# Head norms taken at ScalarE's eviction, forget sums as 12 rows, and later places for the last turns and the gate

## The edit

- ScalarE takes the sums of squares over 128 columns straight from PSUM for the forget queries, forget keys and memory queries (tiles 1, 2 and 3 of `in1b`), and evicts those tiles four slots later by 128 columns with the product of the head's and the row's inverse norm as the scale. VectorE's sum for the forget keys and ScalarE's two `row_squares` go; ScalarE has four roots at slots 16, 31, 39 and 47 in place of two.
- GpSimd multiplies only the memory keys, before the first level.
- The forget gates lie on 12 partitions, three copies of four. VectorE selects one bf16 part for each copy, ahead of the last scans of the gates, and TensorE adds the sums with two matmuls over 12 partitions in place of six over 4. The logits are issued a head at a time.
- Turns, maxima, exponentials and what follows move by a few slots, most of them later by one; the turns and logits of the forget attention move earlier. After the projection, ScalarE converts three halves of `wout` and evicts the last gate before it takes the turned forget rows; the turn of the memory rows stands one half later.

The diff, cut to its core:

```diff
-        fct = sb("fct", [4, 4, S], at=proj_at + 57600)
-        fc_parts = fct[:, 0:2].rearrange("p n s -> p (n s)").bitcast(BF16).rearrange("p (n s) -> p n s", s=S)
+        fct = sb("fct", [FOX_ROWS, 4, S], at=proj_at + 57600)
+        fc_parts = fct[:, 1].bitcast(BF16).rearrange("p (n s) -> p n s", s=S)
...
-        GA_COPIED, FOX_Z, GLA_MIN, FOX_MIN, GLA_SUMS, FOX_SUMS = 1, 2, 3, 4, 5, 6
+        GA_COPIED, FOX_Z, GLA_MIN, FOX_MIN, FOX_SUMS, GLA_SUMS = 1, 2, 3, 4, 5, 6
...
+            HEADS = {1: 0, 2: 8, 3: 24}
+
+            def head_columns(j, b, hh):
+
+                return columns(2 * ((seg["in1b"][2] + j) % 2) + b)[:, hh // 2, (hh % 2) * HD:(hh % 2 + 1) * HD]
+
+            def head_squares(j, b):
+
+                act.wait_ge(pe_half, seg["in1b"][1] + 8 * (j + 1))
+                if (j, b) == (1, 0):
+                    act.wait_ge(evicted, seg["in1b"][2] + 1)
+                for hh in range(4):
+                    y = HEADS[j] + 4 * b + hh
+                    ins = nc.scalar.activation(junk_q[:, 4 * b + hh], head_columns(j, b, hh), ACT.Square, scale=s_rstd[:, b:b + 1],
+                                               accum_out=s_hss[:, y:y + 1])
+                if b:
+                    ins.then_inc(hn["sq"], 1)
+
+            def head_evict(j, b):
+
+                act.wait_ge(hn["rstd"], 1 + j)
+                for hh in range(4):
+                    y = HEADS[j] + 4 * b + hh
+                    ins = nc.scalar.activation(proj1[:, b, (j + 1) * NT + hh * HD:(j + 1) * NT + (hh + 1) * HD], head_columns(j, b, hh),
+                                               ACT.Copy, scale=s_hrstd[:, y:y + 1])
+                if b:
+                    ins.then_inc(evicted, 1)
...
-                if n >= 20 and n % 8 == 4:
+                if n >= 20 and n % 8 == 4 and (n - 20) // 8 not in HEADS:
                     in1_evict((n - 20) // 8)
...
+                for j in HEADS:
+                    for b in range(SB):
+                        if n == 20 + 8 * j + b:
+                            head_squares(j, b)
+                        if n == 24 + 8 * j + b:
+                            head_evict(j, b)
+                if n == 16:
+                    root(1, s_hss[:, 16:24])
+                for j in HEADS:
+                    if n == 23 + 8 * j:
+                        root(1 + j, s_hss[:, HEADS[j]:HEADS[j] + 8])
...
-                if n == 32:
-                    act.wait_ge(evicted, seg["in1b"][2] + 2)
-                    row_squares(proj1[:, :, FQ:FQ + 512], s_hss[:, 0:8])
+                if n == 43:
+                    head_rows(1, qt1, gain2_t[:, G_FQ:G_FQ + 1])
...
-                if n == 41:
-                    root(1, s_hss[:, 0:24])
-                if n == 49:
-                    root(2, s_hss[:, 24:32])
...
                 gla_sparse(n)
+            some("wout", 0, 2)
+            in1_evict(10)
+            some("wout", 2, 3)
             out_hi(8)
-            some("wout", 0, 3)
-            in1_evict(10)
             some("wout", 3, 6)
             out_hi(12)
...
-            normed = (proj1[:, :, FQ:FQ + 512], proj1[:, :, FK:FK + 512], mkv[:, :, 0:512], proj1[:, :, MQ:MQ + 512])
-
-            def normed_rows(m):
-
-                pool.wait_ge(hn["rstd"], m + 1)
-                for n in range(2 * m, 2 * m + 2):
-                    for b in range(SB):
-                        rows_ = normed[n][:, b].rearrange("p (h d) -> p h d", d=HD)
-                        ins = G.tensor_tensor(rows_, rows_, s_hrstd[:, 8 * n + 4 * b:8 * n + 4 * b + 4].unsqueeze(2).to_broadcast([P, 4, HD]),
-                                              ALU.mult)
+            def normed_keys():
+
+                pool.wait_ge(hn["rstd"], 1)
+                for b in range(SB):
+                    rows_ = mkv[:, b, 0:512].rearrange("p (h d) -> p h d", d=HD)
+                    ins = G.tensor_tensor(rows_, rows_, s_hrstd[:, 16 + 4 * b:20 + 4 * b].unsqueeze(2).to_broadcast([P, 4, HD]), ALU.mult)
                 ins.then_inc(hn["rows"], 1)
...
+            normed_keys()
...
-                if l in (0, 2):
-                    normed_rows(l // 2)
...
-            def head_norm_end(m, c):
+            def head_norm_end(m, c, rows_):
 
                 dve.wait_ge(hn["std"], m)
-                V.reciprocal(s_hrstd[:, c], s_hss[:, c]).then_inc(hn["rstd"], 1)
+                if not rows_:
+                    V.reciprocal(s_hrstd[:, c:c + 8], s_hss[:, c:c + 8]).then_inc(hn["rstd"], 1)
+                    return
+                link(V.reciprocal(s_hrstd[:, c:c + 8], s_hss[:, c:c + 8]))
+                both = s_hrstd[:, c:c + 8].rearrange("p (b h) -> p b h", b=SB)
+                V.tensor_tensor(both, both, s_rstd[:, 0:SB].unsqueeze(2).to_broadcast([P, SB, 4]), ALU.mult).then_inc(hn["rstd"], 1)
...
-                if n == 34:
-                    dve.wait_ge(gla["logs"], 2)
-                    link(V.scalar_tensor_tensor(fct[:, 0], fct[:, 0], 0.0, fct[:, 1], ALU.min, ALU.subtract))
-                    link(V.tensor_tensor_scan(fct[:, 2], g_ones[0:4, :], fct[:, 0], 0.0, ALU.mult, ALU.add))
-                if n == 35:
-                    link(V.tensor_copy(fc_parts[:, 0], fct[:, 2]))
-                    link(V.tensor_tensor(fct[:, 3], fct[:, 2], fc_parts[:, 0], ALU.subtract))
-                    link(V.tensor_copy(fc_parts[:, 1], fct[:, 3]))
-                    link(V.tensor_tensor(fct[:, 2], fct[:, 3], fc_parts[:, 1], ALU.subtract))
-                    V.tensor_copy(fc_parts[:, 2], fct[:, 2]).then_inc(gla["gates"], 1)
...
                 if n == 33:
+                    dve.wait_ge(ld["base"], 16)
+                    first, second_, third = (base[0:FOX_ROWS, C_PART + k:C_PART + k + 1] for k in range(3))
+                    link(V.tensor_copy(fc_parts[:, 0], fct[:, 2]))
+                    V.tensor_tensor(fct[:, 3], fct[:, 2], fc_parts[:, 0], ALU.subtract)
+                    link(V.tensor_scalar(fct[:, 0], fct[:, 2], first, None, ALU.mult))
+                    V.tensor_copy(fc_parts[:, 1], fct[:, 3])
+                    link(V.scalar_tensor_tensor(fct[:, 0], fct[:, 3], second_, fct[:, 0], ALU.mult, ALU.add))
+                    link(V.tensor_tensor(fct[:, 2], fct[:, 3], fc_parts[:, 1], ALU.subtract))
+                    V.scalar_tensor_tensor(fc_parts[:, 0], fct[:, 2], third, fct[:, 0], ALU.mult, ALU.add).then_inc(gla["gates"], 1)
+                if n == 33:
...
-                if n == 39:
-                    dve.wait_ge(evicted, seg["in1b"][2] + 3)
-                    products(fk, fk, HD, s_hss[:, 8:16])
-                if n == 40:
-                    dve.wait_ge(hn["sq"], 1)
-                    head_norm(slice(0, 24))
-                if n == 48:
-                    dve.wait_ge(hn["sq"], 2)
-                    head_norm(slice(24, 32))
-                if n == 42:
-                    head_norm_end(1, slice(0, 24))
+                if n == 15:
+                    head_norm(slice(16, 24))
+                if n == 17:
+                    head_norm_end(1, 16, False)
+                for j, c in ((1, 0), (2, 8), (3, 24)):
+                    if n == 22 + 8 * j:
+                        dve.wait_ge(hn["sq"], j)
+                        head_norm(slice(c, c + 8))
+                    if n == 23 + 8 * j:
+                        head_norm_end(1 + j, c, True)
+                if n == 31:
+                    dve.wait_ge(gla["logs"], 2)
+                    link(V.scalar_tensor_tensor(fct[:, 0], fct[:, 0], 0.0, fct[:, 1], ALU.min, ALU.subtract))
+                    link(V.tensor_tensor_scan(fct[:, 2], g_ones[0:FOX_ROWS, :], fct[:, 0], 0.0, ALU.mult, ALU.add))
...
-            def head_logits(m):
+            def head_logits(m, heads=range(2)):
 
                 forget = m <= 2
-                for hh in range(2 * ((m - 1) % 2), 2 * ((m - 1) % 2) + 2):
+                for hh in (2 * ((m - 1) % 2) + k for k in heads):
                     for b in range(SB):
                         keys = P if forget and b == 0 else S
                         o = head_ps(2 * hh + b)[:, 0:keys]
                         ins = mm(o, qt1[:, hh, b * P:(b + 1) * P], kt1[:, hh, 0:keys], start=True, stop=not forget)
                         if forget:
 
-                            one = base[0:4, C_SEL:C_ALL].bitcast(BF16)[:, hh * (S + P):(hh + 1) * (S + P)]
-                            for part in range(3):
-                                c = fc_parts[:, part]
-                                mm(o, c[:, b * P:(b + 1) * P], one[:, 0:keys], start=False, stop=False)
-                                ins = mm(o, one[:, S:S + P], c[:, 0:keys], start=False, stop=part == 2)
-                ins.then_inc(hd["logits"], 1)
+                            one = base[0:FOX_ROWS, C_SEL:C_ALL].bitcast(BF16)[:, hh * (S + P):(hh + 1) * (S + P)]
+                            c = fc_parts[:, 0]
+                            mm(o, c[:, b * P:(b + 1) * P], one[:, 0:keys], start=False, stop=False)
```

(149 more changed lines are left out.)

15 lines of the change are left out of this document (4 added, 11 removed).

## The program it belongs to

```python
proj = rms_norm(h, attn_norm_g) @ w_in
(gq, gk, gv, gg, ga, fq, fk, fv, fg, ff, mq, mg) = jnp.split(proj, _split_points(), axis=-1)
log_a = jax.nn.log_sigmoid(ga @ gla_a_w2 + gla_a_b) / GLA_TAU
gla_o = gla_chunked(heads(gq), heads(gk), heads(gv), heads(log_a))      # 8 heads, gated linear attention
fq_h, fk_h = rms_norm(heads(fq), fox_q_norm_g), rms_norm(heads(fk), fox_k_norm_g)   # over 128 columns
log_f = jax.nn.log_sigmoid(ff + fox_f_b)                                # 4 forget gates a row
fox_o = forgetting_attention(fq_h, fk_h, heads(fv), log_f)   # logits + c_t - c_s, c = cumsum(log_f)
mk, mv = jnp.split(rms_norm(mem, mem_norm_g) @ w_mem_kv, 2, axis=-1)
mem_o = softmax(rms_norm(heads(mq)) @ rms_norm(heads(mk)).T * 128 ** -0.5) @ mv
o = rms_norm(concat[gla_o, fox_o, mem_o]) ; h = h + (o * gate) @ w_out
```

## Baseline

| what | value |
|---|---|
| device time, median of 3 | 2530.32 us |
| the profiled execution's own time, and its span | 2527.56 us, 2525.5 us |
| PE, VectorE, ScalarE, GpSimd busy | 98%, 61%, 49%, 3% of the span |
| PE's share of the chain that ended last | 93% (VectorE 3%, ScalarE 2%, DMA 1%, issue 1%) |
| granted clock of TensorE, 177 to 182 us | 0.83, PE busy 0.49 of 5.00 us |
| granted clock of TensorE, 182 to 186 us | 0.50, PE busy 3.97 of 4.00 us |
| 150 to 160 us | clock 1.00, PE busy 9.06 of 10.00 us, VectorE 9.79 |
| VectorE, the forget sums' subtraction (L1767) and scan (L1768) | 2.11 us and 2.27 us, beside GpSimd's L1319 |

### Its profile

One profiled execution on the slowest core, in us unless ns is written; L12 is line 12 of the kernel. 1 busy time (PEld: TensorE's weight loads), 2 busy tenths in 40 slices (PEclk: granted clock), 3 DMA queues, 4 the chain that ended last, 5 costly groups with the idle time before them and its releaser, 6 DMA issues.

```text
span 2525.5 us, 31458 instructions
## 1 busy us (share of the span) xinstructions
PE 2480.1 (98%) x12038; PEld 2162.5 (86%) x12038; DVE 1551.1 (61%) x1937; ACT 1231.5 (49%) x1585; POOL 80.2 (3%) x67
## 2 busy tenths in 40 slices
PE   8999999999999999999999999999899999999998
PEld 6888888888888888888888778888788888888887
DVE  6585565665656565666555766766655555555557
ACT  6465554544444444445344545565554444444444
POOL 1032120000000000000000000000000000000000
PEclk9999999999999999999999999999999999999999
DMA  9654656666656566656654446675366666666664
GB/s 363 196 167 134 184 191 210 189 201 196 198 198 199 198 199 199 200 196 221 203 180 133 151 140 200 208 265 184 127 206 200 201 201 199 201 200 200 200 201 136
DMA packets 245128, 490.86 MB, mean 194 GB/s; under 512 B 12016, under 2 KB 13328, under 8 KB 244272
## 3 DMA queue, kind: packets, MB, share of 16 engines
q1 hardware_dynamic: 240576, 470.42, 57.7%
q0 software_dynamic: 3888, 16.01, 1.8%
q10 hardware_dynamic: 576, 3.21, 0.3%
HBM read 487.52 MB, written 2.10 MB: 194 GB/s over the span
## 4 chain that ended last, share of the span: by engine, by line
PE 93%; DVE 3%; ACT 2%; DMA 1%; issue 1%; SPq 0%; DVEq 0%; ACTq 0%
PE ps_a L2384 24%; PE ps_a L2386 24%; PE ps_a L2385 24%; PE ps_b L2386 5%; PE ps_b L2384 5%; PE ps_b L2385 5%; DMA raw<-in_w_mem_kv 1%; DVE wlo L1377 1%; PE ps_b L2710 1%; PE ps_b L2504 1%; PE ps_b L2450 1%; ACT whi L587 1%; PE ps_b L2784 0%; PE ps_b L2774 0%; ACT prob L1043 0%
## 5 line engine op out<-in xcount | busy, mean ns | idle before, releaser
L1377 DVE TENSOR_TENSOR wlo<-raw,whi 128x1024 fp32r<-128x1024 f32 x872 | 1072.2, 1240 | 682.0 <-ACT whi L587 680.2
L587 ACT CAST whi<-raw 128x1024 fp32r<-128x1024 f32 x880 | 911.0, 1045 | 999.9 <-PE ps_a L2386 773.3
L2384 PE MATMUL ps_a<-whi,xhi 128*128 128x512 f32 x1888 | 726.3, 385 | 6.4 <-DVE wlo L1377 3.4
L2385 PE MATMUL ps_a<-wlo,xhi 128*128 128x512 f32 x1888 | 718.1, 380 | 0.0
L2386 PE MATMUL ps_a<-whi,xlo 128*128 128x512 f32 x1888 | 718.1, 380 | 0.0
L2384 PEld LDWEIGHTS ps_a<-whi,xhi 128*128 128x128 f32 x1888 | 358.4, 190 | 62.0 <-issue 8.4
L2386 PEld LDWEIGHTS ps_a<-whi,xlo 128*128 128x128 f32 x1888 | 358.3, 190 | 51.0
L2385 PEld LDWEIGHTS ps_a<-wlo,xhi 128*128 128x128 f32 x1888 | 358.6, 190 | 48.7
L2384 PE MATMUL ps_a<-whi,x2hi 128*128 128x512 f32 x640 | 245.6, 384 | 12.5 <-DVE wlo L1377 12.5
L2385 PE MATMUL ps_a<-wlo,x2hi 128*128 128x512 f32 x640 | 243.2, 380 | 0.0
L2386 PE MATMUL ps_a<-whi,x2lo 128*128 128x512 f32 x640 | 243.2, 380 | 0.0
(11 more groups left out here) (389 smaller groups left out, 2220.2 us busy)
## 6 DMA issues: line engine op xcount, KB each, us to landing
raw<-in_w_in SPq DMA_DIRECT2D x108, 1024.0 KB, 5.4
raw<-in_w_up SPq DMA_DIRECT2D x108, 1024.0 KB, 5.4
raw<-in_w_down SPq DMA_DIRECT2D x108, 1024.0 KB, 5.1
raw<-in_w_gate SPq DMA_DIRECT2D x44, 1024.0 KB, 5.1
raw<-in_w_out SPq DMA_DIRECT2D x16, 1024.0 KB, 5.1
raw<-in_w_mix_out SPq DMA_DIRECT2D x16, 1024.0 KB, 6.1
raw<-in_w_br_attn SPq DMA_DIRECT2D x8, 1024.0 KB, 5.0
raw<-in_w_br_pool SPq DMA_DIRECT2D x8, 1024.0 KB, 5.0
```

The lines of the kernel that those rows point to most:

```text
L587: return nc.scalar.copy(o, i)
L1377: return V.tensor_tensor(wlo[:, q % 4], raw[:, c % SLOTS, 2 * j:2 * j + 2], whi[:, q % 4].bitcast(F32), ALU.subtract).then_inc(lo_done, 1)
L2384: mm(o, x0, m0, start=first and j == 0, stop=False)
L2385: mm(o, x0, m1, start=False, stop=False)
```

## On the chip

Run time stayed within half a per cent, down by 0.37%.

The changed kernel takes 2520.47 us, the median of five runs (2518.9 to 2520.7), against 2530.16 us for the kernel before on the same chip (2527.4 to 2530.47). The ratio is 0.9963, with a 95% interval of 0.9952 to 0.9974: 9.7 us, or 0.37%, less. The profiled execution took 2519.57 us, 7.99 us less than the profiled one of before.

A forecast was written before the change was run, and what follows sets the result against it. TensorE was taken to bound the kernel, so other engines' savings count only where they end its waits or clock dips. The terms 4.5 + 2.7 + 2.6 + 2.8 + 1.3 + 0.8 - 1.0 = 13.7 us gave 2516.6 us, range 2511.5 to 2522.5.

The forecast's parts named there:

- the step on 130 to 160 us: Around the first attention level: most of a 0.94 us wait at 150 to 160 closes (0.8 us), against 1 us for ScalarE's work.
- GpSimd's queue: Second attention level: head norms leave the queue ahead of the key product; the wait goes, 4.5 us, and matmuls regain 2.7.
- 32 matmuls less over few partitions: Forget logits: two steps lose 16 thin matmuls each, counted at 1.3 us a step, 2.6 us in all.
- the half clock behind the second step of logits: After the second forget logits step: with fewer thin matmuls, in two places, most of the 5.5 us dip goes, 2.8 us.
- The gap at 371 us: Where ScalarE takes the turned rows ahead of the weights: the 1.35 us gap should close with the new order, 1.3 us.
- The strongest rival: Three ScalarE round trips hold up the weight stream, TensorE waits 5 to 7 us a tile, about 2537 us; slower: 0.02.

## Looking back

### Why the prediction was right, and which of its steps were wrong

The forecast was 2516.6 us, 13.7 less than before; measured were 2520.47 us, 9.7 less, inside its range of 2511.5 to 2522.5. Its largest terms were right in mechanism and size, and one step failed: the one on 130 to 160 us. "The stage" is the stretch from the end of VectorE's piece 30 of `wlo` to the end of its piece 130, about 92 us to 406 or 417 us; it holds all that the change touches, and took 325.41 us before and 313.53 us after.

**The main cause is GpSimd's queue, as forecast.** In the kernel before, four multiplications of head norms (6.25 us) stood in GpSimd's queue ahead of the key product of the second attention level; TensorE stood 4.54 us for that product and then made the level's 16 matmuls at half clock, in 3.75 us. In the changed kernel there is no wait there and the 16 matmuls take 1.78 us. With only those multiplications moved behind the key product, and nothing else of the change, the kernel before went from 2529.75 to 2522.78 us, and the stage from 325.41 to 318.73 us: 6.7 us of the 11.9 us that the whole change gains in its stage. The prediction priced this at 7.2 (4.5 for the wait and 2.7 for the matmuls at half clock behind it).

**The forget logits: both terms the right size.** The forecast took 2.6 us for 32 matmuls less over few partitions; giving the changed kernel its three pairs of selection matmuls back made the stage 2.6 us longer. It took 2.8 us for the half clock behind the second step of logits. In the profiled execution of before that dip cost about 3.4 us: 2.75 in the 5.5 us at 0.50 from 222.5 us on, and 0.6 in the row ahead of them (length, busy time of TensorE, its weight loads, VectorE, ScalarE and GpSimd, then the granted clock, here 0.88):

```profile
217.50:222.50 5.00, 5.00 (x34) 3.11 (x32) 0.00 (x0) 1.04 (x1) 0.00 (x0) 0.88 0.17 65
```

It is gone in the changed kernel. The reason given for it was fewer thin matmuls, and in two places. Either of the two was enough here. With the logits in whole steps again and two pairs, the stage took 313.46 us against 313.53, and all five executions had a mean clock of 0.996. With three pairs a head at a time no execution of seven was below 0.995. With three pairs in whole steps, in a kernel otherwise like the changed one, the mean clock was 0.993 or 0.994 in six of ten executions, which took 3.7 us more than the four others. The profiled one of these ten kept its clock at 1.00 through both steps, so the link to this place rests on the kernel before and on the one with only GpSimd's head norms moved, whose profiles show the dips there.

**The gap at 371 us closed.** Its 1.35 us of idle TensorE behind the turned forget rows are gone: 358 to 365 us, the same place in the changed kernel, has TensorE busy for 7.00 of 7.00 us.

**What failed is the step on 130 to 160 us.** The prediction let most of a wait of 0.94 us at 150 to 160 us close, and charged 1 us for all of ScalarE's new work, 0.2 us together; for VectorE's new work it had no term. Measured, the first attention level's matmuls come 2.9 us later (162.75 us before, 165.90 after, less 0.25 us of a later start). ScalarE's new work for tile 1 makes 2.0 of it, VectorE's longer splitting of the forget sums 0.9, and what GpSimd's subtractions slow makes next to nothing:

- ScalarE's sums, root and eviction of tile 1 (the forget queries) fall into the slots where it also takes the gates' exponential and logarithm. In the changed kernel's timeline of ScalarE a sum over 128 columns out of PSUM is a pair of instructions, eight pairs a tile, and the root pays a table load of its own:

```profile
126.41 0.37 ACT L870 ACTIVATE junk_q<-ps_a,small 128x128 f32<-128x128 f32 x1 [1.49 <-PE ps_a L2413]
126.67 0.19 ACT L870 ACTIVATION_READ_ACCUMULATOR junk_q<-ps_a,small 128x1 f32 x1
...
137.77 1.28 ACT L820 ACT_TABLE_LOAD   x1
139.06 0.21 ACT L820 ACTIVATE small<-small 128x8 f32<-128x8 f32 x1
```

  With tile 1's sums, root and inverse left out, the first level came 2.0 us earlier and the stage took 311.58 us in place of 313.53. That run does not tell ScalarE's part from the inverse's on VectorE, whose three small operations take 0.16 to 0.20 us each. The Trainium skill, ScalarE: Activation LUTs, section "What ACT_TABLE_LOAD costs", gives about 1283 ns for the load and 1380 ns more for a drain; the load agrees with the 1.28 us here, the drain does not, as the root starts at 139.06 us, 0.01 us after its load.

- VectorE now splits the forget sums in seven operations in place of five, as each of the three copies of the rows gets its own part. The first and the last of them in the changed kernel:

```profile
145.93 0.27 DVE L1791 CAST fct<-fct 12x256 bf16<-12x256 f32 x1
...
148.11 0.47 DVE L1797 SCALAR_TENSOR_TENSOR fct<-fct,base 12x256 bf16<-12x256 f32 x1
```

  and in the kernel before:

```profile
150.52 0.28 DVE L1770 CAST fct<-fct 4x256 bf16<-4x256 f32 x1
...
152.04 0.28 DVE L1774 CAST fct<-fct 4x256 bf16<-4x256 f32 x1
```

  The next operation starts at 148.51 and at 152.25 us, so they take 2.6 us in place of 1.7. Even without tile 1's new work VectorE has no gap from 135 us to the piece of `wlo` that TensorE waits for, neither in the kernel before (135.67 to 157.24 us) nor in the run that leaves the tile's sums out (135.42 to 157.94 us): the same operations but for this splitting fill 21.6 us before and 22.5 us there. That is read from the timelines; no run takes it out alone.

- GpSimd's subtractions for the first two levels (6.94 us) still slow VectorE, only now other operations. The forget sums were moved out of its way, from 2.11 and 2.27 us to 0.41 and 0.68 us. What stands beside it now, in the timeline of VectorE of the changed kernel:

```profile
153.08 1.87 DVE L1807 TENSOR_SCALAR small<-small 128x16 f32<-128x16 f32 x1
154.98 2.88 DVE L1808 TENSOR_TENSOR att<-base,small 128x1024 f32<-128x1024 f32 x1
157.78 2.53 DVE L1396 TENSOR_TENSOR wlo<-raw,whi 128x1024 fp32r<-128x1024 f32 x1
```

  and the first two of these in the kernel before:

```profile
153.38 0.16 DVE L1780 TENSOR_SCALAR small<-small 128x16 f32<-128x16 f32 x1
153.57 1.23 DVE L1781 TENSOR_TENSOR att<-base,small 128x1024 f32<-128x1024 f32 x1
```

  The two take 3.4 us more than they did (1.87 + 2.88 - 0.16 - 1.23), which is what the forget sums' first two operations have saved (2.11 + 2.27 - 0.41 - 0.68 = 3.3); the piece of `wlo` behind them took 2.53 us in the kernel before too. The Trainium skill, SBUF — State Buffer, section "Who interferes with whom", says that only the port pair which VectorE and GpSimd share causes contention, as an exclusive lock; the trace agrees in that the smallest operation, of 16 columns, grew more than tenfold. Putting the forget sums back behind the last scans made the stage 1.2 us longer, so their move was a small gain and not the cause of the wait.

**The clock dip behind that wait was free.** The clock fell to 0.50 for most of 151 to 155 us. Three runs have the changed kernel's program up to 190 us and differ only behind it, in the forget logits (three pairs, whole steps, or both). In them TensorE had the same wait of 2.1 us but kept its full clock, then waited 1.3 us more for `wlo`, and came to the first level within 0.1 us of the changed kernel, each counted from its own piece 30. VectorE set the pace until 160 us, whatever TensorE's clock.

**The sum.** In the stage, 4.5 + 2.7 + 2.6 + 3.4 + 1.4 - 2.9 = 11.7 us, against 11.9 measured and 13.7 forecast. Of the terms, 2.7 us too much are the step on 130 to 160 us (a loss of 2.9 in place of 0.2), and the second dip's 0.6 and the gap's 0.1 stand on the other side. The median time moved by 9.7 us, not 11.9: the rest of the program, which is unchanged, took 2070.92 us in the profiled execution of before and from 2072.1 to 2076.1 us in those of the seven other kernels. In the changed kernel's, which took 3.6 us more, 2.2 came where ScalarE waits for the second block's memory rows (3.2 us in place of 1.0; the slowest of their four loads landed after 13.1 us in place of 11.2), and 1.7 us from a clock of 0.57 at 1769 to 1773 us, which that execution of before lacks. Six of the seven, this one among them, have one or two such short dips between 1265 and 1775 us. The forecast had no term for this part, so its distance from the median, 3.9 us, holds about 2 us that no step of it speaks of. The profiled execution of before was a quick one, 2527.56 us with a median of 2530.16, so part of this is chance. How much of the 2 us between stage and median the shifted phase causes stays open.

**The strongest rival did not happen.** It had each of ScalarE's three round trips (sums from PSUM, root, eviction) hold up the weight stream by 5 to 7 us. Only the first, in the slots where the gates' exponential and logarithm also lie, held it up, by 2.0 us; behind the second and third TensorE has no wait.

### What to carry to other kernels

A wait that the trace calls "issue" is found by asking which queue held its producer: here an in-order queue ran 6.25 us of work that nobody needed soon ahead of a 2.5 us product that TensorE stood waiting for, and swapping the two gave 6.7 us with no work saved. Work that is moved to an engine with idle time overall has to be priced in the slots that it falls into: ScalarE is 49% busy over the span, yet the one round trip beside the gates' table loads cost 2.0 us, and behind the two others TensorE never waited. Small operations on an engine without a gap count in full: two more on VectorE, over 12 partitions only, were 0.9 us. Moving an operation out from under a GpSimd instruction gained little (1.2 us), as those that took its place were stretched by as much.

### What the runs showed of the hardware

- A stretch at half clock need not cost anything: with the engine's next operand not ready, the execution with a dip and the three without came to the same milestone within 0.1 us.
- The clock fell behind waits shorter than the largest here: behind the wait of 2.1 us at 149 us in the changed kernel, and not in three runs with the same instructions up to there and the same wait. It also fell with TensorE busy throughout, at steps of logits of which 24 matmuls are over 4 partitions (34 matmuls in 4.5 us; a clock of 0.50 for 5.5 us behind the second step before the change). The Trainium skill, TensorE: Matmul & The Clock Gate, section "What's actually happening", says that the hardware's look at activity runs freely and does not start anew with a kernel; by that the same instructions may or may not meet a dip, and the trace agrees.
- Eight profiled executions took from 2070.9 to 2076.1 us for the same 741 pieces of unchanged program. Differences of 0.1% in the whole time can come from there.
- The mean granted clock of an execution tells apart what a median hides: the ten executions of one kernel fell into four at 0.996 or 0.997, of 2518.57 to 2521.07 us, and six at 0.993 or 0.994, of 2522.75 to 2526.5 us.
